# A decoder layer's second norm: its factor on the gate and up results, and the sampled states' stores between weight loads

## The chip, the cores and the metric

The kernel runs on one NeuronCore of a Trainium2 chip. The metric is the device time of one execution in microseconds (us). The engines named below are TensorE (PE in the profile; its weight loads are PEld), VectorE (DVE), ScalarE (ACT), GpSimd (POOL) and SyncE (SP), which here only issues DMAs.

## The reference

Two layers of a hybrid recurrent decoder run on 512 prompt tokens and 32 sampled tokens (8 sequences of 4). A layer projects the normed input, runs three kinds of recurrent heads, and then does what the change touches:

```python
def _rmsnorm(x, w):
    xf = x.astype(jnp.float32)
    return xf * lax.rsqrt(jnp.mean(xf * xf, axis=-1, keepdims=True) + EPS) * w.astype(jnp.float32)
...
    x = x + jnp.einsum('bte,ed->btd', mix, w_out)

    h2 = _rmsnorm(x, norm2_w).astype(dt)
    gate, up = jnp.split(jnp.einsum('btd,df->btf', h2, w_gate_up), 2, axis=-1)
    x = x + jnp.einsum('btf,fd->btd', jax.nn.silu(gate) * up, w_down)
    return x, C, n, m, S_gd, new_buf, S_hg
```

The model width is 1024, the feed-forward width 2816, everything is fp32. The layer's new recurrent states, of the prompt and of the samples, are outputs too.

## The kernel before

Activations stand with features on the 128 partitions and all 544 tokens on the free axis, so `m.x` is 8 tiles of 128x544 (`KT` = 8), and a token is a column. A product of two fp32 matrices is made of three matmul passes over operands split in a high and a low half (`three_passes`, L307 to L309): ACT writes the high half (a cast, L347 for weights, L410 for activations), DVE subtracts it from the operand to get the low half (L351, L414).

`output_phase` runs once per layer, in groups. A group is 512 output columns of a weight matrix: 8 weight slabs of 128x512 (one per tile of the contracted axis, `slot0` to `slot7`), each used by 24 matmuls of 272 tokens into the 8 PSUM banks (four column tiles by two halves of the tokens), so 192 matmuls. Groups 0 and 1 are the output projection (`OUT` = 2, weights `w_out`), groups 2 to 12 the gate and up columns (`UP` = 11, weights `w_gate_up`; banks 0 to 3 hold gate results, banks 4 to 7 up results), and then the down projection runs over 22 activation tiles, twice. There is one raw, one high and one low copy of each slab: the load of a slab's next group waits for the low half of the last, and its high half waits until PE has used the slab (`slabs.used`).

Every engine's queue is written out by hand, and waits are on semaphores:

- SP: the 16 loads of `w_out`, then the 17 stores of the sampled states (`store_states`, L923 to L931), then all loads of `w_gate_up` and `w_down`.
- DVE adds the results of group 0 to `m.x[0:4]` and those of group 1 to `m.x[4:8]` (`add`, L2977).
- The norm between group 1 and group 2: ACT squares the 8 tiles (`norm_square`, L366), DVE sums the squares (`norm_sum`, L380, 7 sums), PE sums over the partitions with a matrix of ones, one fp32 matmul for each half of the tokens, into banks 0 and 1 (`norm_total`, L387), and ACT makes the factor `rstd` with Ln and Exp (L395, L398). DVE then writes `h = x * w * rstd` (`norm_apply`, L423), and ACT and DVE split it.
- In the gate groups ACT applies Silu to banks 0 to 3 into `silu` (`gates`, L2919) and DVE multiplies it with banks 4 to 7 into `m.act` (`product`, L2985). A bank is free for the next group once it is read (`first_banks_read`, `last_banks_read`).
- `m.act` lies over memory that held the sampled states, so DVE waits for all their stores (`state_stored`) ahead of its loop over gate groups.

Of the kernel before, what the change touches and what calls it, by code (L numbers as in the profile page):

```python
# [27 lines left out]
P = 128  # L28
# [98 lines left out]
class Memory:  # L127


    def __init__(self, nc, stack, const_at, n_const):  # L130
        self.nc, self.stack = nc, stack
        self.words = nc.sbuf_bytes_remaining // 4 // 8 * 8 - 8
        self.arena = self.words - ARENA
        self.all = stack.enter_context(nc.sbuf_tensor("sbuf", [P, self.arena], F32))
        self.area, self.tensors = None, 0
        self.top = 0
        self.bank = [stack.enter_context(nc.psum_tensor(f"bank{i}", [P, 512], F32)) for i in range(8)]
        self.const = self.take(n_const)
# [4 lines left out]
        work = self.top  # L143
        self.mlF = self.take(4, TOK)
# [768 lines left out]
STORES = 16 * (4 * H + 1)  # L913


def store_states(sp, m, d, l, st, who, last_m, sig):

    one = bass.ds(l, 1)
    for h in range(H):
        odd = h % 2  # L920
        half, pair = slice(64 * odd, 64 * odd + 64), h // 2
        seqs = slice(odd, odd + 1) if who == "p" else slice(0, NSEQ)
        sp.dma_start(d[who + "_S"][one, :, h].rearrange("o b k v -> k (o b) v"), st["S_gd"][:, h]  # L923
                     ).then_inc(sig["state_stored"], 16)
        sp.dma_start(d[who + "_C"][one, :, h].rearrange("o b k v -> k (o b) v"),
                     st["C_ml"][half, pair, seqs, 0:DKM]).then_inc(sig["state_stored"], 16)
        sp.dma_start(d[who + "_n"][one, :, h].rearrange("o b (k x) -> k (o b) x", x=1),
                     st["C_ml"][half, pair, seqs, DKM:]).then_inc(sig["state_stored"], 16)
        sp.dma_start(d[who + "_H"][one, :, h].rearrange("o b k v -> k (o b) v"), st["S_hg"][half, pair, seqs]
                     ).then_inc(sig["state_stored"], 16)  # L930
    sp.dma_start(d[who + "_m"][one].rearrange("o b h -> (o b) h"), last_m  # L931
                 ).then_inc(sig["state_stored"], 16)


HALVES = tuple((odd, slice(64 * odd, 64 * odd + 64)) for odd in range(2))
# [1859 lines left out]
def output_phase(nc, m, d, l, st):  # L2795
# [2 lines left out]
    one = bass.ds(l, 1)  # L2798
    OUT, UP = D // 512, FF // 256
    DOWN0 = OUT + UP  # L2800
    silu, rstd = m.silu, m.rstd2

    spare = silu.rearrange("p (k x) n -> p k (x n)", k=2)
# [22 lines left out]
    with parts, phase(nc) as (sig, block):  # L2826
# [12 lines left out]
        def _(sp):  # L2839
            with sp.Fori(0, OUT) as j:  # L2840
                for k in range(KT):
                    slabs.load(sp, k, j, rows_of(d["w_out"], one, k, bass.ds(j * 512, 512)))
            store_states(sp, m, d, l, st, "s", m.mcol_s[DSEQ - 1:SAMP:DSEQ, :], sig)
            w = d["w_gate_up"].rearrange("l p (g n) -> l p g n", g=2)
            with sp.Fori(0, UP) as j:
                for k in range(KT):
# [6 lines left out]
            sp.wait_ge(sig["state_stored"], STORES)  # L2853

        @block.tensor
# [40 lines left out]
        def _(act):  # L2896
# [6 lines left out]

            def tile(e):
                if e == 0:
                    act.wait_ge(sig["last_banks_read"], 4 + 4 * (OUT + 1))
                elif e <= FT:

                    act.wait_ge(sig["last_banks_read"], 4 + 4 * DOWN0)
                if e >= KT:  # L2910

                    act.wait_ge(*spent(sig, e - 2))
# [1 line left out]

            def gates(g):
                for b in range(4):
                    act.wait_ge(sig["bank_done"], 8 * g + b + 1)
                    act.wait_ge(sig["last_banks_read"], 4 * g + b + 1)
                    act.activation(silu[:, b, :], m.bank[b][:, 0:HALF], ACT.Silu).then_inc(sig["first_banks_read"], 1)  # L2919

            for k in range(3):
                h.high(act, k, wait=False)
# [3 lines left out]
                    h.high(act, k + 3, wait=False)  # L2926
            for k in range(KT):
                high(k, 1)
            for k in range(6):
                high(k, 2)  # L2930
                if k >= 2:

                    t = k - 2
                    act.wait_ge(sig["first_banks_read" if t < 2 else "last_banks_read"], 4 + 2 * (t % 2) + 2)
                    norm_square(act, m, sig, t, sq[t])
            for t in range(4):
                act.wait_ge(sig["first_banks_read" if t < 2 else "last_banks_read"], 8 + 2 * (t % 2) + 2)
                norm_square(act, m, sig, 4 + t, sq[4 + t])
            nc.scalar.preload_act_table_set(EXP_LN)
            norm_rstd(act, m, sig, rstd)  # L2940
            for k in range(KT):
                h.high(act, k)
                if k < 2:
                    high(6 + k, 2)
            with act.Fori(OUT, DOWN0 - 1) as g:
                for k in range(6):
                    high(k, g + 1)
# [11 lines left out]
        def _(dve):  # L2959
            def low(s, n):  # L2960
                slabs.low(dve, s, n)
# [10 lines left out]
            def add(g, j):  # L2972

                for b in range(8):
# [2 lines left out]
                    dve.tensor_tensor(x, x, m.bank[b][:, 0:HALF], ALU.add  # L2977
                                      ).then_inc(sig["first_banks_read" if b < 4 else "last_banks_read"], 1)

            def product(g):  # L2980
                for b in range(4):
                    dve.wait_ge(sig["bank_done"], 8 * g + 4 + b + 1)
                    dve.wait_ge(sig["first_banks_read"], 4 * g + b + 5)
                    out = m.act[:, bass.ds(2 * (g - OUT) + b // 2, 1), HALF_OF[b % 2]]
                    dve.tensor_tensor(out.rearrange("p o n -> p (o n)"), silu[:, b, :], m.bank[4 + b][:, 0:HALF],  # L2985
                                      ALU.mult).then_inc(sig["last_banks_read"], 1)

            slabs.all_split(dve)
            dve.sem_inc(sig["first_banks_read"], 4)
            dve.sem_inc(sig["last_banks_read"], 4)  # L2990
            for k in range(3):
                h.low(dve, k)
            for k in range(KT):
# [5 lines left out]
            add(0, 0)  # L2999
            for k in (6, 7):  # L3000
                low(k, 1)
            for k in range(6):
                low(k, 2)
                if k >= 4:
                    norm_sum(dve, m, sig, k - 2, sq)
            add(1, 1)
            for t in range(4, KT + 1):
                norm_sum(dve, m, sig, t, sq)
            norm_apply(dve, m, sig, h, m.colw[:, 56:64], rstd, lambda k: low(6 + k, 2) if k < 2 else None, KT)
            dve.wait_ge(sig["state_stored"], STORES)  # L3010
            with dve.Fori(OUT, DOWN0 - 1) as g:
                for k in range(6):
                    low(k, g + 1)
                product(g)
                for k in (6, 7):
                    low(k, g + 1)
            for e in range(6):
                low_down(e)
            tile(0)
            product(DOWN0 - 1)  # L3020
            tile(1)
            down(low_down, tile, lambda g: add(g, g - DOWN0))
# [116 lines left out]
```

## Time and profile before

| | us |
|---|---|
| median of 3 runs (2002.43 to 2010.03) | 2008.43 |
| the profiled execution | 2008.11 |
| its span, first to last instruction | 2006.3 |
| TensorE matmul busy | 1795.3 (89%) |
| VectorE busy | 913.0 (46%) |
| ScalarE busy | 826.9 (41%) |
| GpSimd busy | 97.9 (5%) |

The mean granted TensorE clock was 0.931 of full speed. An engine's busy time is an average over stages of different kinds: the recurrences in the middle of a layer, and the projections, where TensorE is busy nearly without a break. The 1.8 us between the execution's time and its span lie outside the instructions.

### The profile page before, as it was taken

To read this page: it belongs to the slowest core of one execution; us is meant where nothing else is said; L and a number is where in the kernel's file an instruction comes from. 1 tells how busy PE (TensorE), PEld (TensorE's weight loads), DVE (VectorE), ACT (ScalarE), POOL (GpSimd) and SP (SyncE) were. 2 spreads that over 40 slices of the span, in tenths; PEclk is the share of its full clock that TensorE was granted. 3 is DMA by queue.
4 is the path that set the end of the run, shared out by engine and by line. 5 is a ranking of instruction groups with operands and counts; after the bars stand their busy time and mean duration, and the time that the engine had idled before them with its cause. 6 is when DMAs were issued, how large, how long until landed. Compare 5 with 4: busy or idle time off the path is not lost. (4 is left out here: it accounts for less than half of the span.)

```text
span 2006.3 us, 35901 instructions
## 1 busy us (share of the span) xinstructions
PE 1795.3 (89%) x13698; PEld 1712.8 (85%) x13698; DVE 913.0 (46%) x1960; ACT 826.9 (41%) x1850; POOL 97.9 (5%) x163
## 2 busy tenths in 40 slices
PE   5999968877889999999889997888789799999995
PEld 5999958766679999999889997787659799999995
DVE  4274267643553222244354733666543622223344
ACT  4235546543333333333242365555512533333332
POOL 0021010003000000000002011000300000000000
PEclk8999999987789999999989999999678899999997
DMA  4321000003463323322042210000309333233211
GB/s 170 92 86 64 1 5 1 1 1 72 114 118 90 89 85 88 105 80 74 5 144 81 75 43 4 1 1 1 72 1 162 108 89 89 85 87 116 69 37 45
DMA packets 128708, 132.84 MB, mean 66 GB/s; under 512 B 32630, under 2 KB 95522, under 8 KB 128584
## 3 DMA queue, kind: packets, MB, share of 16 engines
q1 hardware_dynamic: 128584, 131.22, 23.6%
q8 instruction: 73, 1.20, 0.3%
q14 instruction: 51, 0.42, 0.1%
HBM read 121.53 MB, written 9.66 MB: 65 GB/s over the span
## 5 line engine op out<-in xcount | busy, mean ns | idle before, releaser
L307 PE MATMUL bank<-arena 128*128 128x272 f32 (+4 forms) x3488 | 1014.7, 291 | 31.8 <-DVE arena L414 14.7
L309 PE MATMUL bank<-arena 128*128 128x272 f32 (+4 forms) x3488 | 1011.8, 290 | 0.0
L308 PE MATMUL bank<-arena 128*128 128x272 f32 (+4 forms) x3488 | 1007.5, 289 | 0.0
L307 PEld LDWEIGHTS bank<-arena 128*128 128x128 f32 (+1 forms) x3488 | 655.9, 188 | 38.8 <-issue 25.2
L308 PEld LDWEIGHTS bank<-arena 128*128 128x128 f32 (+1 forms) x3488 | 657.2, 188 | 3.0 <-issue 2.1
L309 PEld LDWEIGHTS bank<-arena 128*128 128x128 f32 (+1 forms) x3488 | 656.9, 188 | 0.9
L351 DVE TENSOR_TENSOR arena<-sbuf,arena 128x512 fp32r<-128x512 f32 x296 | 201.2, 689 | 342.3 <-ACT arena L347 342.2
L347 ACT CAST arena<-sbuf 128x512 fp32r<-128x512 f32 x296 | 180.7, 623 | 344.5 <-PE bank L309 304.8
L2969 DVE TENSOR_TENSOR arena<-sbuf,arena 128x544 fp32r<-128x544 f32 x88 | 63.8, 725 | 143.2 <-ACT arena L2913 143.2
L2913 ACT CAST arena<-sbuf 128x544 fp32r<-128x544 f32 x88 | 56.9, 647 | 163.2 <-PE bank L309 160.0
L347 ACT CAST arena<-arena 128x512 fp32r<-128x512 f32 (+1 forms) x128 | 77.8, 622 | 112.2 <-PE bank L309 104.9
L351 DVE TENSOR_TENSOR arena<-arena 128x512 fp32r<-128x512 f32 (+1 forms) x128 | 87.3, 701 | 80.2 <-ACT arena L347 79.8
L718 DVE COPY sbuf<-bank 128x260 f32<-128x260 f32 (+9 forms) x96 | 30.3, 371 | 118.3 <-PE bank L309 118.3
L2985 DVE TENSOR_TENSOR sbuf<-sbuf,bank 128x272 f32 (+1 forms) x88 | 32.8, 433 | 84.6 <-PE bank L309 81.8
L2033 PE MATMUL bank<-arena 128*128 128x128 f32 x384 | 55.8, 290 | 14.9 <-ACT arena L2268 14.5
L2033 PEld LDWEIGHTS bank<-arena 128*128 128x128 f32 x384 | 47.8, 195 | 21.5 <-ACT arena L2268 21.4
L2553 DVE COPY_PREDICATED arena<-sbuf,bank 128x256 f32<-128x256 uint32 x48 | 23.3, 486 | 88.7 <-PE bank L2033 88.7
L730 DVE SCALAR_TENSOR_TENSOR sbuf<-sbuf 128x512 f32<-128x512 f32 x72 | 57.7, 802 | 2.6
L1964 PE MATMUL bank<-sbuf,arena 128*128 128x128 f32 x272 | 43.7, 284 | 12.9 <-DVE arena L2553 4.8
L2025 PE MATMUL bank<-arena 128*128 128x128 f32 x384 | 51.4, 277 | 3.3 <-DVE arena L2488 2.0
L2025 PEld LDWEIGHTS bank<-arena 128*128 128x128 f32 x384 | 46.6, 192 | 5.1 <-ACT arena L2257 2.8
L2919 ACT ACT_TABLE_LOAD x20 | 25.7, 1283 | 55.9 <-PE bank L309 55.9
(371 smaller groups left out, 1851.8 us busy)
## 6 DMA issues: line engine op xcount, KB each, us to landing
sbuf<-in_w_gate_up SPq DMA_DIRECT2D x176, 256.0 KB, 3.1
arena<-in_w_in SPq DMA_DIRECT2D x96, 256.0 KB, 2.8
sbuf<-in_w_down SPq DMA_DIRECT2D x88, 256.0 KB, 2.6
arena<-in_w_in SPq DMA_DIRECT2D x32, 260.0 KB, 2.6
sbuf<-in_w_out SPq DMA_DIRECT2D x32, 256.0 KB, 4.3
sbuf<-in_state_gdn_S SPq DMA_DIRECT2D x8, 512.0 KB, 6.0
out_s_S<-sbuf SPq DMA_DIRECT2D x8, 512.0 KB
arena<-in_x_prompt SPq DMA_DIRECT2D x4, 512.0 KB, 7.7
```

Of the source, the lines that this page charges most:

```text
L307: pe.matmul(out, wH, hH, start=first, stop=False)
L308: pe.matmul(out, wH, hL, start=False, stop=False)
L309: return pe.matmul(out, wL, hH, start=False, stop=last)
L347: act.copy(self.highs[:, s, 0:width], self.raw[:, s, 0:width]).then_inc(self.sig[f"slot{s}_high"], 1)
L351: dve.tensor_tensor(self.lows[:, s, 0:width], self.raw[:, s, 0:width], self.highs[:, s, 0:width].bitcast(F32), ALU.subtract).then_inc(self ...
L730: dve.scalar_tensor_tensor(out=acc[b], in0=src, scalar=w, in1=acc[b], op0=ALU.mult, op1=ALU.add).then_inc(sig[f"conv{b}"], 1)
L1964: mm = pe.transpose(bank[:, base + k * P:base + (k + 1) * P], src(k), ident)
L2025: mm = pe.matmul(B0[:, h * T:(h + 1) * T], A[c % 2][:, h], x[:, h], start=True, stop=True)
L2033: mm = pe.matmul(B0[:, h * T:(h + 1) * T], Y[:, h], twice(p1[:, h]), start=True, stop=True)
L2913: act.copy(act_parts(e % FT)[0], m.act[:, e % FT]).then_inc(sig["act_high"], 1)
L2969: dve.tensor_tensor(low, m.act[:, e % FT], high.bitcast(F32), ALU.subtract).then_inc(sig["act_split"], 1)
L2985: dve.tensor_tensor(out.rearrange("p o n -> p (o n)"), silu[:, b, :], m.bank[4 + b][:, 0:HALF], ALU.mult).then_inc(sig["last_banks_read"], 1)
```

## The change

The norm's weight and its factor are taken apart. DVE writes `h = x * w` (`made`) as soon as a tile of `x` is final, without the factor; the factor, which belongs to a token and so to a column, is multiplied onto the gate and up results as they leave the banks (`scaled`): four instructions write the scaled gates into `silu`, four the scaled ups into `m.act`. Silu then works in place in `silu`, and `product` multiplies `silu` and `m.act` in SBUF, behind new semaphores `gate_silu` and `products`. PE's first gate group takes slabs 0 to 3 with banks 0 to 5 alone, puts the two ones-matmuls of the norm into banks 6 and 7, waits for both Ln (`rstd_ln`), makes up slabs 0 to 3 for banks 6 and 7, and goes on with slabs 4 to 7.

The stores of the sampled states are cut into one piece per head (`store_head`, four DMAs), and stand behind the loads of gate group 0 and between halves of the next two groups' loads. The first two gate groups' tiles of `m.act` lie over `mlF`, not over the states (`KEPT` = 2), so DVE's wait for the stores moves behind two rounds of its loop.

```diff
+            load_group(0, range(KT))
+            store_head(sp, d, l, st, "s", 0, sig)
+            load_group(1, range(4))
+            store_head(sp, d, l, st, "s", 1, sig)
+            load_group(1, range(4, KT))
+            store_head(sp, d, l, st, "s", 2, sig)
+            load_group(2, range(4))
+            store_head(sp, d, l, st, "s", 3, sig)
+            store_maxima(sp, d, l, "s", m.mcol_s[DSEQ - 1:SAMP:DSEQ, :], sig)
+            load_group(2, range(4, KT))
+            with sp.Fori(3, UP) as j:
+                load_group(j, range(KT))
...
+            EARLY, SPARE = 4, (6, 7)
...
+            for k in range(EARLY):
+                slabs.wait(pe, k, OUT)
+                pe.wait_ge(sig["h_split"], KT + k + 1)
+                part(k, range(6))
+            pe.wait_ge(sig["square_sum"], KT - 1)
+            for half in range(2):
+                pe.wait_ge(sig["last_banks_read"], 4 * OUT + SPARE[half] % 4 + 1)
+                pe.matmul(m.bank[SPARE[half]][:, 0:HALF], m.c("ones"), sq[0][:, HALF_OF[half]], start=True, stop=True
+                          ).then_inc(sig["total"], 1)
+            pe.wait_ge(sig["rstd_ln"], 2)
+            for k in range(EARLY):
+                part(k, SPARE)
+            for k in range(EARLY, KT):
...
+                part(k, range(8))
...
-            pe.wait_ge(sig["first_banks_read"], 4 + 4 * OUT)
-            norm_total(pe, m, sig, sq[0])
-            pe.wait_ge(sig["rstd_ln"], 2)
-            feature_group(pe, m, sig, slabs, h, OUT, OUT, h_base=KT)
+            first_gate_group(pe)
...
-                    act.wait_ge(sig["bank_done"], 8 * g + b + 1)
-                    act.wait_ge(sig["last_banks_read"], 4 * g + b + 1)
-                    act.activation(silu[:, b, :], m.bank[b][:, 0:HALF], ACT.Silu).then_inc(sig["first_banks_read"], 1)
+                    act.wait_ge(sig["first_banks_read"], 4 * g + b + 5)
+                    act.activation(silu[:, b, :], silu[:, b, :], ACT.Silu).then_inc(sig["gate_silu"], 1)
...
+            def made(k):
+                dve.tensor_scalar(m.hT[:, k], m.x[:, k], m.colw[:, 56 + k:57 + k], None, ALU.mult
+                                  ).then_inc(sig["h_made"], 1)
+
+            def scaled(g):
+                for b in range(4):
...
+                    dve.tensor_tensor(silu[:, b, :], m.bank[b][:, 0:HALF], rstd[:, HALF_OF[b % 2]], ALU.mult
+                                      ).then_inc(sig["first_banks_read"], 1)
+                for b in range(4):
...
+                    dve.tensor_tensor(out.rearrange("p o n -> p (o n)"), m.bank[4 + b][:, 0:HALF], rstd[:, HALF_OF[b % 2]],
+                                      ALU.mult).then_inc(sig["last_banks_read"], 1)
...
+                    dve.tensor_tensor(x, silu[:, b, :], x, ALU.mult).then_inc(sig["products"], 1)
...
-            norm_apply(dve, m, sig, h, m.colw[:, 56:64], rstd, lambda k: low(6 + k, 2) if k < 2 else None, KT)
-            dve.wait_ge(sig["state_stored"], STORES)
-            with dve.Fori(OUT, DOWN0 - 1) as g:
-                for k in range(6):
-                    low(k, g + 1)
-                product(g)
+            with dve.Fori(OUT, OUT + KEPT) as g:
+                gate_group(g)
+            dve.wait_ge(sig["state_stored"], STORES)
+            with dve.Fori(OUT + KEPT, DOWN0 - 1) as g:
+                gate_group(g)
```

PE's queue at the norm. `arena8` and `arena9` are the weight slabs' high and low halves, `arena10` and `arena11` those of `h`. Before, from the last matmuls of group 1 to the first of group 2:

```order
L307 MATMUL bank7<-arena10,arena8 128x272
L308 MATMUL bank7<-arena11,arena8 128x272
L309 MATMUL bank7<-arena10,arena9 128x272
L387 MATMUL bank0<-sbuf 128x272
L387 MATMUL bank1<-sbuf 128x272
L307 MATMUL bank0<-arena10,arena8 128x272
L308 MATMUL bank0<-arena11,arena8 128x272
L309 MATMUL bank0<-arena10,arena9 128x272
```

Now, at the ones-matmuls, which are L2905 in the changed file (its lines of the three passes are L308 to L310):

```order
L308 MATMUL bank5<-arena10,arena8 128x272
L309 MATMUL bank5<-arena11,arena8 128x272
L310 MATMUL bank5<-arena10,arena9 128x272
L2905 MATMUL bank6<-sbuf 128x272
L2905 MATMUL bank7<-sbuf 128x272
L308 MATMUL bank6<-arena10,arena8 128x272
L309 MATMUL bank6<-arena11,arena8 128x272
L310 MATMUL bank6<-arena10,arena9 128x272
```

The ones-matmuls moved from ahead of the group to behind its first 72 matmuls (4 slabs by 18).

DVE's queue from the low half of group 2's slab 5 on, towards the gate loop. Before:

```order
L351 TENSOR_TENSOR arena<-sbuf,arena 128x512
L380 TENSOR_TENSOR sbuf<-sbuf 128x544
L2977 TENSOR_TENSOR sbuf<-sbuf,bank 128x272 x8
L380 TENSOR_TENSOR sbuf<-sbuf 128x544 x5
L423 SCALAR_TENSOR_TENSOR sbuf<-sbuf 128x544 x2
L414 TENSOR_TENSOR arena<-sbuf,arena 128x544
L351 TENSOR_TENSOR arena<-sbuf,arena 128x512
```

Now (L352 is a weight's low half, L381 a sum of squares, L3044 the adds, L3048 `made`, L415 a low half of `h`):

```order
L352 TENSOR_TENSOR arena<-sbuf,arena 128x512
L381 TENSOR_TENSOR sbuf<-sbuf 128x544
L3044 TENSOR_TENSOR sbuf<-sbuf,bank 128x272 x8
L3048 TENSOR_SCALAR sbuf<-sbuf 128x544 x4
L415 TENSOR_TENSOR arena<-sbuf,arena 128x544 x4
L381 TENSOR_TENSOR sbuf<-sbuf 128x544 x5
L352 TENSOR_TENSOR arena<-sbuf,arena 128x512 x2
```

Between the adds and the five last sums of squares stand four `made` and four low halves of `h` now; the multiplication behind the factor (L423) is gone.

## Rows read from the trace of the kernel before

**Rows 1.** The page's first part: busy us, share of the span, instructions.

```profile
PE 1795.3 (89%) x13698; PEld 1712.8 (85%) x13698; DVE 913.0 (46%) x1960; ACT 826.9 (41%) x1850; POOL 97.9 (5%) x163
```

**Rows 2.** PE's longest wait: waiting line <- releaser: us in total, times, longest.

```profile
PE bank L387 <- DVE sbuf L380: 18.3, 4, 7.2
```

**Rows 3.** Timeline of layer 0's second norm: start us, us, engine, line, operation, idle before.

```profile
580.61 0.29 PE L309 MATMUL bank<-arena 128*128 128x272 f32 x1
...
586.30 0.72 DVE L380 TENSOR_TENSOR sbuf<-sbuf 128x544 f32<-128x544 f32 x1
587.17 2.15 PE L387 MATMUL bank<-sbuf 128*128 128x272 f32 x4 [6.27 <-DVE sbuf L380]
589.36 0.40 ACT L395 ACTIVATE sbuf<-bank 128x272 f32<-128x272 f32 x1 [0.51 <-PE bank L387]
592.96 0.56 PE L307 MATMUL bank<-arena 128*128 128x272 f32 x1 [3.64 <-DVE arena L414]
...
597.01 0.29 PE L307 MATMUL bank<-arena 128*128 128x272 f32 x1
```

**Rows 4.** The same places in layer 1.

```profile
1560.39 0.29 PE L309 MATMUL bank<-arena 128*128 128x272 f32 x1
1573.67 0.57 PE L307 MATMUL bank<-arena 128*128 128x272 f32 x1 [3.63 <-DVE arena L414]
...
1579.89 0.29 PE L307 MATMUL bank<-arena 128*128 128x272 f32 x1
```

**Rows 5.** Stretches: us, busy us of PE, PEld, DVE, ACT, POOL, granted clock, DMA, GB/s.

```profile
585.00:588.00 3.00, 0.83 (x2) 0.75 (x3) 1.99 (x3) 0.71 (x1) 0.00 (x0) 0.50 0.01 3
592.00:596.00 4.00, 3.04 (x13) 3.07 (x14) 4.00 (x7) 2.21 (x5) 0.00 (x0) 0.50 0.21 63
700.00:800.00 100.00, 100.00 (x796) 100.00 (x795) 28.05 (x49) 34.92 (x57) 0.00 (x0) 1.00 0.30 87
```

**Rows 6.** Timeline of DVE and ACT around the adds, layer 0.

```profile
554.10 3.09 DVE L2977 TENSOR_TENSOR sbuf<-sbuf,bank 128x272 f32<-128x272 f32 x8 [1.98 <-PE bank L309]
574.28 1.92 ACT L347 CAST arena<-sbuf 128x512 fp32r<-128x512 f32 x3 [16.86 <-DMA sbuf<-in_w_gate_up]
580.85 2.87 DVE L2977 TENSOR_TENSOR sbuf<-sbuf,bank 128x272 f32<-128x272 f32 x8
583.64 3.38 DVE L380 TENSOR_TENSOR sbuf<-sbuf 128x544 f32<-128x544 f32 x5
```

**Rows 7.** Durations: a line's instructions (min/median/max ns); six squares of the final norm.

```profile
L727 DVE TENSOR_SCALAR sbuf<-sbuf x24: 478/481/1241, 112.1 to 1145.5; 128x512 f32<-128x512 f32 x24
...
1977.67 3.40 ACT arena L366 x6
```

**Rows 8.** Two short breaks of PE in the input projections, and the stretches behind them.

```profile
133.39 0.36 PE L307 MATMUL bank<-arena 128*128 128x272 f32 x1 [2.09 <-ACT sbuf L573]
1115.18 0.36 PE L307 MATMUL bank<-arena 128*128 128x272 f32 x1 [2.09 <-ACT sbuf L573]
...
133.40:135.00 1.60, 1.60 (x13) 1.60 (x14) 1.26 (x6) 1.60 (x7) 0.00 (x0) 1.00 0.44 137
1117.00:1119.00 2.00, 2.00 (x10) 2.00 (x10) 0.86 (x2) 0.06 (x1) 0.00 (x0) 0.50 0.18 46
```

**Rows 9.** Timeline of one gate group's end, and of the last one's, with what follows.

```profile
642.58 1.48 DVE L2985 TENSOR_TENSOR sbuf<-sbuf,bank 128x272 f32 x4 [3.92 <-PE bank L309]
...
859.84 1.57 DVE L2985 TENSOR_TENSOR sbuf<-sbuf,bank 128x272 f32<-128x272 f32 x4 [2.87 <-ACT sbuf L2919]
862.12 0.72 DVE L2969 TENSOR_TENSOR arena<-sbuf,arena 128x544 fp32r<-128x544 f32 x1 [0.71 <-ACT arena L2913]
```

**Rows 10.** SP's queue in layer 0: first and last of 17 stores, the loads behind.

```profile
539.17 0.42 SPq L923 DMA_DIRECT2D out_s_S<-sbuf  x1
...
565.09 0.76 SPq L931 DMA_DIRECT2D out_s_m<-sbuf  x1
566.28 249.12 SPq L342 DMA_DIRECT2D sbuf<-in_w_gate_up  x88
```

More of the change, by code:

```diff
@@ L2853, in _, with first_gate_group, part @@
             sp.wait_ge(sig["state_stored"], STORES)
+        def first_gate_group(pe):
+            EARLY, SPARE = 4, (6, 7)
+            def part(k, banks):
+                for b in banks:
+                    t, half = b // 2, b % 2
+                    if k == 0:
+                        pe.wait_ge(sig["first_banks_read" if b < 4 else "last_banks_read"], 4 * OUT + b % 4 + 1)
+                    tile = slice(t * P, (t + 1) * P)
+                    mm = three_passes(pe, m.bank[b][:, 0:HALF], slabs.highs[:, k, tile], slabs.lows[:, k, tile],
+                                      h.highs[:, k, HALF_OF[half]], h.lows[:, k, HALF_OF[half]], k == 0, k == KT - 1)
+                    if k == KT - 1:
+                        mm.then_inc(sig["bank_done"], 1)
+                    elif b == 7:
+                        mm.then_inc(slabs.used(k), 1)
+            for k in range(EARLY):
[11 more added lines that the diff above has]
+            for k in range(EARLY, KT):
+                slabs.wait(pe, k, OUT)
+                pe.wait_ge(sig["h_split"], KT + k + 1)
+                part(k, range(8))
         @block.tensor
@@ L2928, in _, with moving @@
                 high(k, 1)
+            def moving(k):
+                if k < KT - 1:
+                    act.wait_ge(slabs.used(k), 1 + OUT)
+                else:
+                    act.wait_ge(sig["bank_done"], 8 * OUT)
+                h.high(act, k)
             for k in range(6):
                 high(k, 2)
-                if k >= 2:
-                    t = k - 2
+                if k < 4:
+                    moving(k)
+                    t = k
                     act.wait_ge(sig["first_banks_read" if t < 2 else "last_banks_read"], 4 + 2 * (t % 2) + 2)
                     norm_square(act, m, sig, t, sq[t])
-            for t in range(4):
-                act.wait_ge(sig["first_banks_read" if t < 2 else "last_banks_read"], 8 + 2 * (t % 2) + 2)
-                norm_square(act, m, sig, 4 + t, sq[4 + t])
+            for t in range(4, KT):
+                moving(t)
+                norm_square(act, m, sig, t, sq[t])
             nc.scalar.preload_act_table_set(EXP_LN)
[L2940 to L2944, printed above, removed]
+            for half in range(2):
+                act.wait_ge(sig["total"], half + 1)
+                act.activation(rstd[:, HALF_OF[half]], m.bank[6 + half][:, 0:HALF], ACT.Ln, scale=1.0 / D, bias=EPS
+                               ).then_inc(sig["rstd_ln"], 1)
+            act.wait_ge(sig["rstd_ln"], 2)
+            act.activation(rstd, rstd, ACT.Exp, scale=-0.5).then_inc(sig["rstd"], 1)
+            for k in (6, 7):
+                high(k, 2)
             with act.Fori(OUT, DOWN0 - 1) as g:
@@ L3001, in _ @@
                 low(k, 1)
+            dve.wait_ge(sig["first_banks_read"], 8)
+            dve.wait_ge(sig["last_banks_read"], 8)
+            for k in range(4):
+                made(k)
             for k in range(6):
                 low(k, 2)
+                if k < 4:
+                    h.low(dve, k, KT)
                 if k >= 4:
@@ L3006, in _, with gate_group @@
             add(1, 1)
+            for k in range(4, KT):
+                dve.wait_ge(sig["first_banks_read" if k < 6 else "last_banks_read"], 8 + 2 * (k % 2) + 2)
+                made(k)
+            for k in range(4, KT):
+                h.low(dve, k, KT)
             for t in range(4, KT + 1):
                 norm_sum(dve, m, sig, t, sq)
-            norm_apply(dve, m, sig, h, m.colw[:, 56:64], rstd, lambda k: low(6 + k, 2) if k < 2 else None, KT)
-            dve.wait_ge(sig["state_stored"], STORES)
-            with dve.Fori(OUT, DOWN0 - 1) as g:
+            for k in (6, 7):
+                low(k, 2)
+            dve.wait_ge(sig["rstd"], 1)
+            def gate_group(g):
                 for k in range(6):
                     low(k, g + 1)
-                product(g)
+                scaled(g)
                 for k in (6, 7):
                     low(k, g + 1)
+                product(g)
+            with dve.Fori(OUT, OUT + KEPT) as g:
[3 more added lines that the diff above has]
+                gate_group(g)
             for e in range(6):
@@ L3019, in _ @@
             tile(0)
+            scaled(DOWN0 - 1)
             product(DOWN0 - 1)
```

57 lines of the change are left out of this document (33 added, 24 removed).

## The prediction

> **What bounds the kernel now.** I read the page's busy shares first: PE is busy 89% of the span, about twice as much as any other engine [rows 1], so time is won where PE stands idle or runs slowly. The list of PE's waits comes next. At its head stands the ones-matmul of a norm, L387, that waits for the sums of squares: 18.3 us in four waits, the longest 7.2 us [rows 2]. Two of the four are the second norm of a layer, which the change takes apart, so the timelines there are the third view.
>
> I call the end of the output projection's group 1 T0: its last matmul's start plus one matmul's pitch. The pitch is 100 us / 796 = 0.1256 us where PE runs without a break at full clock [rows 5]. In layer 0 T0 is 580.61 + 0.13 = 580.74, and the gate group's first matmul starts at 592.96 [rows 3]: a hole of 12.22 us. Meanwhile the granted clock falls to 0.50, the lower level, 1.2 GHz, and it is still there at 592 to 596 [rows 5]. So the first 18 matmuls, from 592.96 to 597.01, take 4.05 us instead of 18 x 0.1256 = 2.26: 1.79 us lost. In layer 1 the hole is 1573.67 - 1560.52 = 13.15, and 27 matmuls take 1579.89 - 1573.67 = 6.22 instead of 3.39: 2.83 lost [rows 4]. The norm costs 14.01 + 15.98 = **30.0 us**. Inside a run of groups there is nothing to win: PE is busy 100.00 of 100.00 us [rows 5].
>
> **The change, part by part.**
>
> *PE starts the gate group at T0.* Tiles 0 to 3 of `x` are final with group 0's adds, which start at 554.10 and take 3.09 us [rows 6], 23 us before T0. Their `made`, high and low halves stand between the weight halves of group 2, one set per slab; these come at PE's pace of 24 x 0.1256 = 3.01 us a slab, and DVE has two instructions in each such step. The gate weights that ACT waited 16.86 us for, until 574.28 [rows 6], were behind the stores [rows 10] and stand ahead of them now, so all four sets are there before T0. PE goes on for 4 x 18 = 72 matmuls, 9.04 us. I cost these at nothing new: they are the group's own.
>
> *The factor's chain beside them.* (a) The adds of group 1 were held up by late weight halves and began only at 580.85 [rows 6]; now they run in step with the banks, as in group 0, where they ended at 557.19, 0.57 after that group's end (T0 - 192 x 0.1256 = 556.62). (b) Four `made`: the nearest row is a tensor-scalar of 512 columns, 0.481 us [rows 7], 0.51 for 544; the first ends at T0 + 1.08. (c) ACT alternates a cast and a square, eight in all; six squares take 3.40 us, a pitch of 0.55 [rows 7]. From T0 + 1.13 on, the last cast ends at 1.13 + 6 x 0.55 + 0.65 = T0 + 5.08. (d) DVE's last low half of `h` starts there, about 0.7 us, then five sums in 3.38 [rows 6]: T0 + 9.2. (e) The hand to PE took 587.17 - 587.02 = 0.15 [rows 3], so the ones-matmuls start at T0 + 9.35, PE having waited 0.3. (f) From there to the second Ln took 589.36 - 587.17 = 2.19 at the lower clock [rows 3]; at the full one I take half, 1.10 (ends: 1.10 and 2.19). (g) That Ln takes 0.40, the hand back 0.15, and the first matmul behind a wait 0.1 more than its pitch. Sum of what PE loses: 0.3 + 1.10 + 0.40 + 0.15 + 0.1 = **2.05 us a layer, 4.1 in all**.
>
> *Exp and weight slabs 6 and 7.* Their casts stand behind the Exp now: Exp, two casts and a low half, four instructions of about 0.7 us like the squares, casts and sums of [rows 6, 7], behind the second Ln's end at T0 + 10.85, so about T0 + 13.7; PE wants slab 6 at T0 + 11.1 + 3.0 + 2 x 3.01 = T0 + 20. Free.
>
> *Evacuation.* DVE does eight multiplications from banks in each group, and four in SBUF, for four before. From a bank they take 1.48 us for four in the loop, 0.35 each after the first [rows 9], under the 3 x 0.1256 = 0.38 us in which PE finishes a bank. So they keep step, and end about 0.5 us after a group's end; PE wants bank 7 again 7 x 0.38 = 2.6 us after it. Covered, with 2 us to spare. Silu's reads from SBUF instead of a bank have no row of their own; the SBUF products neither. I bound each by 0 and by the 0.43 of the first bank product, off PE's path while that spare lasts.
>
> *Into the down projection* the spare does not last. Before, the last group's products ended at 861.41, and the second activation tile's low half at 862.84 [rows 9]. PE wants that tile one slab after the group's end. That end lies about 0.5 before the products', at 860.9, so 863.9, 1.1 us of slack. Now four more products, 4 x 0.37 = 1.5, stand in between: a wait of **0.4 us a layer, 0.8 in all** (ends 0 and 1.5).
>
> *Stores.* They take SP from 539.17 to 565.85, 26.7 us, for 17 DMAs [rows 10], about 6.6 a head. A head now stands ahead of four loads that PE wants 20 to 35 us later: slabs 0 to 3 of group 3 can be loaded from about T0 - 19 on and are used from T0 + 26. DVE's new wait for the stores comes behind two gate groups, about T0 + 52, and the last head is issued by about T0 + 30. Nothing, while these margins hold.
>
> Sum: 30.0 - 4.1 - 0.8 = 25.1. Against the profiled execution's own time, 2008.11 - 25.1 = **1983.0 us**. That execution is 0.3 under the median of the runs.
>
> **The rivals.**
>
> *The clock falls in the new break (B).* The break at 133.39 and the one at 1115.18 are equal, 2.09 us, and PE was in full run ahead of both; behind the first the granted clock is 1.00, behind the second 0.50 [rows 8]. The new break is shorter (0.3, then about 0.65 us idle, with ones-matmuls between), which speaks against a fall, but a break does not decide it alone. Price by the rows: 1.8 to 2.8 us a layer, 1987.6 if in both.
>
> [...]
>
> *The chain is late (C).* If ACT's and DVE's steps do not overlap, the chain is the one of before, 587.17 - 580.74 = 6.43, plus 4 x 0.51 + 4 x 0.55 + 4 x 0.7 = 7.0: PE waits 13.4 - 9.04 = 4.4 instead of 0.3, and the clock falls: 1983.0 + 8.2 + 4.6 = 1995.8. For it speaks that 12 instructions are put ahead of the sums; against, that in the final norm squares went at 0.55 with sums beside them [rows 7].
>
> *Weights are late (D).* The 16.86 us wait [rows 6] shows what loads behind stores can do. With margins of some 20 us, all 26.7 us of stores would have to go ahead at a bad place; if PE then stands one head's 6.6 us a layer and runs on at the lower clock, 1983.0 + 2 x (6.6 + 2.3) = 2000.8, which is the price I use.
>
> The Trainium skill's DMA: Bandwidth & Descriptors, section Queues, rings and completion order, says that an engine takes one ring's descriptors in order, which speaks against stores between loads. By it the loads behind a head would land about 6.6 us later; the margins here are wider.
>
> *Slower: evacuation becomes the bound (E).* In the loop each scaled multiplication has three waits with register values behind it, for two at the product before. Bank 0 is done 7 x 0.38 = 2.65 ahead of the group's end, and 0.1 goes to the hand-over; with a pitch of p the eighth ends 8p - 2.55 after the group's end, and PE wants bank 7 at 2.65: a cost of 8p - 5.2 a group from p = 0.65 on. Over 22 groups it takes back all 25.1 from p = 0.79 on; at 0.85, 1983.0 + 22 x 1.6 = 2018. Against it: 0.35 in the same loop [rows 9].
>
> *Nothing comes forward (F).* PE finds tiles 0 to 3 unsplit or the weights not there at T0, and the hole stays: 2008.
>
> **How the numbers follow.** Forecast 0.62, B 0.18, C 0.09, D 0.04, E 0.04, F 0.03. The forecast's own range is 1979 to 1986. Upwards B and half of C belong inside 8 in 10: 1991. Downwards: no wait at all in (e) and none at the down projection give 1981.6, and single runs of before went down 6 us from their median; 1977. About 0.5%, 10 us, is what a measurement of this kernel can tell from no change: faster than 1998 are the forecast, B and C, 0.89; D and F lie within it, 0.07; E is slower, 0.04.
>
> **What would show it.** The profile after should have L387's successor start about 9.3 us behind T0, not 6 to 7 with PE idle; PE idle under 1.5 us at each second norm; granted clock 1.00 in the 10 us behind it; PE's waits for L380 down from 18.3 to about 5 us (the first norms stay); the multiplications out of banks in step with PE, with no wait of a matmul for DVE's bank reads in the loop; no wait of ACT for gate weights in groups 2 to 5. The forecast is wrong if PE's wait for the sums is over 2 us, if PE waits at each group, or if clocks of 0.50 stand behind the new break.

## The result, and the profile after

The changed kernel takes 1974.73 us (median of 4 runs, 1972.98 to 1977.35); the kernel before took 2006.31 beside it (median of 4, with one run more than the table above has). The ratio is 0.9844, interval 0.982 to 0.9868: faster. The forecast was 1983.0 in a range of 1977 to 1991, so the direction is right and the time lies 2.3 us below the range. The profiled execution of the new kernel took 1977.35, with a span of 1975.5 and a mean granted clock of 0.943 (before: 2008.11, 2006.3 and 0.931).

The page's first part after, which answers to [rows 1]:

```profile
PE 1780.4 (90%) x13698; PEld 1697.2 (86%) x13698; DVE 974.2 (49%) x2136; ACT 831.0 (42%) x1850; POOL 97.3 (5%) x163
```

DVE has 2136 instructions for 1960: eight multiplications more in each of 11 groups and two layers make the 176, and 61 us of work. PE has the same 13698 matmuls and is 15 us less busy, at a mean granted clock of 0.943 for 0.931.

PE's waits (waiting line <- releaser: us in total, times, longest), which answer to [rows 2]. Lines stand some lower in the new file: L387 is L388, L380 is L381, L307 is L308.

```profile
PE bank L388 <- DVE sbuf L381: 5.7, 2, 3.5
...
PE bank L308 <- ACT sbuf L3006: 1.0, 2, 0.5
PE bank L308 <- DVE arena L3036: 0.8, 2, 0.4
```

The wait for the sums has two places left, the first norm of each layer; the second norm's two are gone from it. What is new is small: 0.5 us a layer for the second Ln (L3006), and 0.4 a layer at the down projection (L3036).

PE at layer 0's second norm (start us, us, engine, line, operation, idle before), against [rows 3]; then the same place in layer 1, against [rows 4]:

```profile
586.10 0.29 PE L310 MATMUL bank<-arena 128*128 128x272 f32 x1
586.35 1.18 PE L2905 MATMUL bank<-sbuf 128*128 128x272 f32 x4
588.02 0.39 PE L308 MATMUL bank<-arena 128*128 128x272 f32 x1 [0.49 <-ACT sbuf L3006]
...
1552.09 0.29 PE L310 MATMUL bank<-arena 128*128 128x272 f32 x1
1552.34 1.18 PE L2905 MATMUL bank<-sbuf 128*128 128x272 f32 x4
1554.01 0.39 PE L308 MATMUL bank<-arena 128*128 128x272 f32 x1 [0.49 <-ACT sbuf L3006]
```

The hole of 12.22 us (13.15 in layer 1) is a break of 588.02 - 586.23 = 1.79, in which the ones-matmuls run for 1.18. T0 in layer 0 is 586.10 + 0.13 - 72 x 0.1256 = 577.19.

The stretches behind it (us, busy us of PE, PEld, DVE, ACT, POOL, granted clock, DMA, GB/s), with 200 us of gate groups, against [rows 5]:

```profile
586.00:588.00 2.00, 1.54 (x8) 0.85 (x6) 0.30 (x1) 0.80 (x2) 0.00 (x0) 1.00 0.04 8
588.00:592.00 4.00, 3.98 (x31) 3.98 (x32) 1.64 (x3) 3.97 (x6) 0.00 (x0) 1.00 0.11 18
...
600.00:800.00 200.00, 200.00 (x1591) 200.00 (x1590) 83.36 (x174) 74.73 (x120) 0.00 (x0) 1.00 0.37 96
```

The clock stays at full behind the break (0.50 before), and in the gate groups PE has no gap at all.

DVE's chain to the sums in layer 0, and ACT's Ln, against [rows 6]:

```profile
574.71 3.09 DVE L3044 TENSOR_TENSOR sbuf<-sbuf,bank 128x272 f32<-128x272 f32 x8 [1.35 <-PE bank L310]
577.72 1.74 DVE L3048 TENSOR_SCALAR sbuf<-sbuf 128x544 f32<-128x544 f32 x4
...
582.27 0.73 DVE L415 TENSOR_TENSOR arena<-sbuf,arena 128x544 fp32r<-128x544 f32 x1 [0.37 <-ACT arena L411]
582.91 3.38 DVE L381 TENSOR_TENSOR sbuf<-sbuf 128x544 f32<-128x544 f32 x5
...
587.12 0.86 ACT L3006 ACTIVATE sbuf<-bank 128x272 f32<-128x272 f32 x2 [3.02 <-PE bank L2905]
```

One gate group's evacuation in the loop (L3056 gates, L3061 ups, L3069 products), against [rows 9], and the down projection's first wait:

```profile
601.04 1.52 DVE L3056 TENSOR_TENSOR sbuf<-bank,sbuf 128x272 f32<-128x272 f32 x4 [2.25 <-PE bank L310]
602.48 1.53 DVE L3061 TENSOR_TENSOR sbuf<-bank,sbuf 128x272 f32 x4
...
605.13 1.49 DVE L3069 TENSOR_TENSOR sbuf<-sbuf 128x272 f32 x4
...
848.65 0.39 PE L308 MATMUL bank<-arena 128*128 128x272 f32 x1 [0.38 <-DVE arena L3036]
```

To see where the time went I cut the span at SP's first load or store of each phase and compare phase by phase. The two output phases are the only ones that the change touches:

| us | before | after | difference |
|---|---|---|---|
| output phase, layer 0 | 473.4 | 461.3 | -12.1 |
| output phase, layer 1 | 471.7 | 458.1 | -13.6 |
| both | 945.1 | 919.4 | **-25.7** |
| all that the change does not touch | 1061.2 | 1056.1 | **-5.1** |
| span | 2006.3 | 1975.5 | -30.8 |

The forecast was 25.1, and the changed phases gave 25.7. What was not forecast are 5 us in phases whose instructions are the same in both kernels. The experiments had two questions: are these 5 us an effect of the change or of the execution, and do the 25.7 come by the steps of the prediction?

### The profile page after: what moved, and what is told of

The parts are those of the page before. It is cut to its first block and busy times, and to the rows that moved or that the text cites. A ratio compares the mean times of both kernels' runs of the same rounds, so it can differ in the third digit from the quotient of the medians.

```text
span 1975.5 us, 36241 instructions
## 1 busy us (share of the span) xinstructions
PE 1780.4 (90%) x13698; PEld 1697.2 (86%) x13698; DVE 974.2 (49%) x2136; ACT 831.0 (42%) x1850; POOL 97.3 (5%) x163
## 5 line engine op out<-in xcount | busy, mean ns | idle before, releaser
L308 PE MATMUL bank<-arena 128*128 128x272 f32 (+4 forms) x3488 | 1011.0, 290 | 26.4 <-DVE arena L352 13.1
L310 PE MATMUL bank<-arena 128*128 128x272 f32 (+4 forms) x3488 | 1008.3, 289 | 0.0
L308 PEld LDWEIGHTS bank<-arena 128*128 128x128 f32 (+1 forms) x3488 | 652.2, 187 | 33.2 <-issue 16.5
L310 PEld LDWEIGHTS bank<-arena 128*128 128x128 f32 (+1 forms) x3488 | 653.2, 187 | 0.9
L352 DVE TENSOR_TENSOR arena<-sbuf,arena 128x512 fp32r<-128x512 f32 x296 | 201.0, 689 | 298.0 <-ACT arena L348 298.0
L3036 DVE TENSOR_TENSOR arena<-sbuf,arena 128x544 fp32r<-128x544 f32 x88 | 63.8, 725 | 141.7 <-ACT arena L2970 141.7
L352 DVE TENSOR_TENSOR arena<-arena 128x512 fp32r<-128x512 f32 (+1 forms) x128 | 87.2, 701 | 77.2 <-ACT arena L348 76.8
L3056 DVE TENSOR_TENSOR sbuf<-bank,sbuf 128x272 f32<-128x272 f32 x88 | 33.7, 439 | 47.6 <-PE bank L310 47.6
L2975 ACT ACTIVATE sbuf<-sbuf 128x272 f32<-128x272 f32 x88 | 33.5, 432 | 48.2 <-DVE sbuf L3056 48.2
```

Of the source, the lines that this page charges most:

```text
L308: pe.matmul(out, wH, hH, start=first, stop=False)
L310: return pe.matmul(out, wL, hH, start=False, stop=last)
L352: dve.tensor_tensor(self.lows[:, s, 0:width], self.raw[:, s, 0:width], self.highs[:, s, 0:width].bitcast(F32), ALU.subtract).then_inc(self ...
L3036: dve.tensor_tensor(low, m.act[:, e % FT], high.bitcast(F32), ALU.subtract).then_inc(sig["act_split"], 1)
L3056: dve.tensor_tensor(silu[:, b, :], m.bank[b][:, 0:HALF], rstd[:, HALF_OF[b % 2]], ALU.mult).then_inc(sig["first_banks_read"], 1)
```

## The experiments

Output phases below are both layers' together, from each kernel's profiled execution. "The rest" is the span without them.

### Both kernels once more

Nothing is edited; each of the two kernels ran again.

> The kernel before once more, unchanged. In the two profiles the two output phases together are 25.7 us shorter after the change (473.4 + 471.7 = 945.1 before, 461.3 + 458.1 = 919.4 after), as forecast (25.1), but the rest of the program, which the change does not touch, is 5.0 us shorter too. Theory (chance): the rest varies between executions by falls of the granted clock, so here the output phases take 945 +- 2 again, while the rest may lie anywhere from 1055 to 1062. Rival (systematic): the rest of the kernel before is slower by about 5 us in each execution, so it is 1061 again, +- 1.

> The changed kernel once more, unchanged. Theory (chance): output phases 919 +- 2 again; the rest anywhere from 1055 to 1062; against the kernel before, the median over more executions lies near -26 us (ratio 0.987). Rival (systematic): the rest is 1056 +- 1 again and the ratio stays near 0.9845 (-31 us).

| | median us (runs) | output phases | rest |
|---|---|---|---|
| before, first execution | | 945.1 | 1061.2 |
| before, again | 2002.52 (12) | 948.9 | 1051.0 |
| after, first execution | | 919.4 | 1056.1 |
| after, again | 1974.84 (5) | 919.8 | 1053.2 |

Further runs of the kernel before, beside these: 2002.41, median of 26, from 1992.05 to 2007.14. Before again to them: 1.0003 (0.9989 to 1.0018); after again to them: 0.9868 (0.9847 to 0.989). The rest of the unchanged kernel came out 10.2 us shorter than in its first execution, shorter even than after's. So the 5 us belong to the execution; that they are a lasting effect of the change falls. The medians agree: they differ by 2002.41 - 1974.84 = 27.6 us, and the output phases, on average 947.0 in the two executions of before and 919.6 in those of after, by 27.4, which leaves nothing for the rest. The output phases of before missed the expected 945 ± 2 upward. Its layer 1 shows why. SP there (first, longest and last of its stores, and the loads behind), then ACT and PE:

```profile
1508.21 0.42 SPq L923 DMA_DIRECT2D out_s_S<-sbuf  x1
...
1515.41 4.94 SPq L929 DMA_DIRECT2D out_s_H<-sbuf  x1
...
1538.12 0.76 SPq L931 DMA_DIRECT2D out_s_m<-sbuf  x1
1539.30 6.30 SPq L342 DMA_DIRECT2D sbuf<-in_w_gate_up  x2
```

```profile
1548.12 0.62 ACT L347 CAST arena<-sbuf 128x512 fp32r<-128x512 f32 x1 [21.90 <-DMA sbuf<-in_w_gate_up]
...
1562.55 2.15 PE L387 MATMUL bank<-sbuf 128*128 128x272 f32 x4 [12.86 <-DVE sbuf L380]
```

The same 17 stores took 1538.88 - 1508.21 = 30.7 us for 26.7 in [rows 10], ACT waited 21.90 us for gate weights for 16.86 in [rows 6], and PE stood 12.86 us before the ones-matmuls where it had stood 6.3 and 7.2. The old norm's price is no constant; the new one's was the same in both executions (919.4, 919.8).

### The stores alone

The kernel before with the change's SP order and the later wait of DVE, and the old norm.

```diff
-            store_states(sp, m, d, l, st, "s", m.mcol_s[DSEQ - 1:SAMP:DSEQ, :], sig)
...
+            load_group(0, range(KT))
+            store_head(sp, d, l, st, "s", 0, sig)
+            load_group(1, range(4))
...
-            dve.wait_ge(sig["state_stored"], STORES)
-            with dve.Fori(OUT, DOWN0 - 1) as g:
...
+            with dve.Fori(OUT, OUT + KEPT) as g:
+                gate_group(g)
+            dve.wait_ge(sig["state_stored"], STORES)
+            with dve.Fori(OUT + KEPT, DOWN0 - 1) as g:
+                gate_group(g)
```

> The kernel before with the stores of the sampled states between the weight loads and DVE's wait for them moved, but with the old norm. If the weights' lateness held up the adds of group 1, these now run in step with the banks and the sums end at T0 + 3.9 instead of 6.3 (layer 0) and 7.2 (layer 1): 5.8 us in all, 939 for the output phases, and up to 4.6 more if the clock does not fall in the shorter break: 945 to 935. Rival: the norm's chain is bound by the squares and sums themselves and the stores' place is worth nothing alone: 945.

1994.65 us (12 runs), ratio 0.9961 (0.9945 to 0.9977), output phases 937.4. DVE's adds and sums in layer 0, and then PE's next matmuls, with the ones-matmuls of layer 1 as the last row:

```profile
576.30 3.09 DVE L3002 TENSOR_TENSOR sbuf<-sbuf,bank 128x272 f32<-128x272 f32 x8 [1.34 <-PE bank L310]
579.31 3.38 DVE L381 TENSOR_TENSOR sbuf<-sbuf 128x544 f32<-128x544 f32 x5
```

```profile
582.84 1.16 PE L388 MATMUL bank<-sbuf 128*128 128x272 f32 x4 [3.92 <-DVE sbuf L381]
587.62 0.57 PE L308 MATMUL bank<-arena 128*128 128x272 f32 x1 [3.63 <-DVE arena L415]
...
1558.73 2.15 PE L388 MATMUL bank<-sbuf 128*128 128x272 f32 x4 [3.92 <-DVE sbuf L381]
```

The adds start while PE still works on the last banks; in [rows 6] they started behind T0. So step (a) of the prediction is shown by itself: with the stores out of the way of the weight loads, DVE no longer has weight halves to catch up. That is worth 7.7 us (945.1 to 937.4; 7.8 by the ratio), as the theory had it, and the rival (945) falls. The break stays, now 3.92 + 3.63 us of idle time with the ones-matmuls between.

### The norm alone

The changed kernel with all 17 stores ahead of the gate loads again.

```diff
+            store_states(sp, m, d, l, st, "s", m.mcol_s[DSEQ - 1:SAMP:DSEQ, :], sig)
...
-            load_group(0, range(KT))
-            store_head(sp, d, l, st, "s", 0, sig)
-            load_group(1, range(4))
...
+            with sp.Fori(0, UP) as j:
+                for k in range(KT):
```

> The changed kernel with the stores back in one piece ahead of the gate weights. If the two parts need each other, ACT gets the weights at about T0 - 6.5, the adds start only about T0 + 1.8 and the factor's chain is late by 4 to 5 us a layer, with the clock falling in the longer break: output phases 928 to 933. Rival: the parts are independent and the stores' place costs only what it costs in the kernel before (6 us or less): 920 to 925.

1991.05 us (9 runs), ratio 0.9951 (0.9933 to 0.997), output phases 932.1. The timeline of ACT and DVE in layer 0, then PE's new wait (both layers) and layer 0's timeline of PE, with a stretch behind the wait; L2892 are the ones-matmuls here:

```profile
570.81 0.62 ACT L348 CAST arena<-sbuf 128x512 fp32r<-128x512 f32 x1 [16.50 <-DMA sbuf<-in_w_gate_up]
...
580.41 2.86 DVE L3031 TENSOR_TENSOR sbuf<-sbuf,bank 128x272 f32<-128x272 f32 x8
```

```profile
PE bank L308 <- DVE sbuf L3031: 7.2, 2, 4.0
```

```profile
580.98 0.57 PE L308 MATMUL bank<-arena 128*128 128x272 f32 x1 [3.20 <-DVE sbuf L3031]
592.63 1.08 PE L2892 MATMUL bank<-sbuf 128*128 128x272 f32 x4
```

```profile
582.00:584.00 2.00, 2.00 (x11) 2.00 (x10) 2.00 (x6) 0.23 (x1) 0.00 (x0) 0.50 0.30 102
```

The weights are late, the low halves of weights and of `h` run up to the adds, and PE's first gate group waits up to 4.0 us for the banks that the adds still have to read. The time is the expected one, but the wait stands at another place than expected: not before the ones-matmuls, which wait for nothing, but at the start of the group, 7.2 us in both layers, and the matmuls behind it lose another 2.6 and 2.3 us at the lower clock. That is 12.1 of the 12.5 us above the changed kernel.

Alone the two parts give 7.7 and 13.0 us, together 25.7. The base matters here: from before again's 948.9 the two would be 11.5 and 16.8 and nearly add up to the 29.1 that before again and after again lie apart. The ratios of the runs do not hang on one execution, and by them the parts give 7.8 and 9.8 us alone and 26.4 together. So the rival that they are independent (920 to 925) falls: the norm's early start needs a DVE that has no weight halves left to write when the banks are done, and only the interleaved stores bring the weights early enough for that.

### Less work ahead of the ones-matmuls

How many slabs PE multiplies before it needs the sums is one number. Four are 9.04 us; three are 6.8, two 4.5.

```diff
-            EARLY, SPARE = 4, (6, 7)
+            EARLY, SPARE = 3, (6, 7)
```

> The changed kernel with two weight slabs instead of four ahead of the norm's sum (36 matmuls, 4.5 us of cover instead of 9.0). Theory (the cover pays for the chain, which ends at T0 + 9.1 whatever PE does): PE waits 4.6 us more at each norm, and if a break of that length lets the clock fall, 2 to 3 us more go behind it: output phases 919.6 + 9.2 = 928.8, up to 934.5 with the clock. Rival (the sums are late because PE's early matmuls hold up ACT or DVE, so with less of them they end earlier): under 925.

> The same with three slabs (54 matmuls, 6.8 us). Theory: PE waits 2.3 us more at each norm, output phases 919.6 + 4.6 = 924.2, up to 929 if the clock falls behind a break of 2.3 us (behind the breaks of 2.09 us it fell in one of two). Rival as for two slabs: under 922.

Two slabs: 1988.24 us (5 runs), ratio 0.9924 (0.9897 to 0.9951), output phases 934.4. Three: 1988.22 (4 runs), 0.9903 (0.9867 to 0.994), 930.05. PE's ones-matmuls in layer 0 with two slabs, with three, and the stretches behind the latter:

```profile
582.92 2.18 PE L2905 MATMUL bank<-sbuf 128*128 128x272 f32 x4 [4.48 <-DVE sbuf L381]
```

```profile
586.96 2.18 PE L2905 MATMUL bank<-sbuf 128*128 128x272 f32 x4 [2.22 <-DVE sbuf L381]
```

```profile
587.00:590.00 3.00, 2.51 (x5) 1.50 (x6) 0.00 (x0) 1.19 (x3) 0.00 (x0) 0.50 0.00 0
590.00:594.00 4.00, 4.00 (x20) 4.00 (x20) 2.04 (x4) 3.72 (x6) 0.00 (x0) 0.55 0.19 51
594.00:598.00 4.00, 4.00 (x34) 4.00 (x33) 1.53 (x3) 1.24 (x2) 0.00 (x0) 1.00 1.02 269
```

The second slab less puts 4.48 - 2.22 = 2.26 us more of idle time before the ones-matmuls, a slab's 18 matmuls: the sums come at their own time, whatever PE does meanwhile, so the chain's 9.2 us was a true bound, and the rival (under 925, under 922) falls. Two slabs lie inside the theory's range, three 1 us above it. The clock fell behind 2.22 us of idle time too, in both layers, and the ones-matmuls take 2.18 us for 1.18. Three slabs cost 930.05 - 919.6 = 10.4 us: 2 x 2.1 of added idle time, and 6.2 are left for the clock. Of these the rows give 2.8 a layer, 1.0 in the ones-matmuls and 1.8 in the first 16 matmuls behind them. This is what rival B describes, at the upper end of its price of 1.8 to 2.8. The rows are of one execution; the four runs with three slabs lie between 1980.34 and 1992.61 us, all above the changed kernel's median.

### Evacuation made twice as long

In the changed kernel DVE reads every bank of the gate groups twice, the first result into memory that nobody reads, so its eight multiplications a group are sixteen.

```diff
+            def again(g, b):
+                dve.wait_ge(sig["spare"], 8 * (g - OUT) + 8)
+                dve.tensor_tensor(m.hT[:, b, 0:HALF], m.bank[b][:, 0:HALF], rstd[:, HALF_OF[b % 2]], ALU.mult
+                                  ).then_inc(sig["spare"], 1)
...
+                    again(g, b)
                     dve.tensor_tensor(silu[:, b, :], m.bank[b][:, 0:HALF], rstd[:, HALF_OF[b % 2]], ALU.mult
...
+                    again(g, 4 + b)
```

> The changed kernel in which DVE reads every gate and up bank twice (once into memory that nobody reads), 16 reads a group for 8: the price of a slow evacuation. Theory by the formula of the prediction, with 0.36 us a read: the last read ends 16 x 0.36 - 2.55 = 3.2 us after a group's end, PE wants bank 7 at 2.65, so PE waits some 0.6 us in each of 22 groups: +12 us. Rival: PE's waits are hidden (nothing, because the matmuls' own order leaves more room), +0 to 3; or the late Silu and products pile up, over +20.

2006.19 us (10 runs), ratio 1.0005 (0.9985 to 1.0024), output phases 947.6, that is 28 more than the changed kernel, where the formula of rival E gave 12. DVE's last reads of a group (L3053 is the added one, L3068 the up results), the matmuls that start behind them, and PE's wait at the down projection, with a stretch behind it in layer 0:

```profile
684.02 0.43 DVE L3068 TENSOR_TENSOR sbuf<-bank,sbuf 128x272 f32 x1
684.36 0.43 DVE L3053 TENSOR_TENSOR sbuf<-bank,sbuf 128x272 f32<-128x272 f32 x1
684.71 0.43 DVE L3068 TENSOR_TENSOR sbuf<-bank,sbuf 128x272 f32 x1
```

```profile
684.50 0.40 PE L308 MATMUL bank<-arena 128*128 128x272 f32 x1
684.73 0.29 PE L309 MATMUL bank<-arena 128*128 128x272 f32 x1
...
685.19 0.40 PE L308 MATMUL bank<-arena 128*128 128x272 f32 x1
```

```profile
PE bank L308 <- DVE arena L3036: 4.4, 2, 2.2
```

```profile
866.00:868.00 2.00, 2.00 (x11) 2.00 (x10) 2.00 (x4) 2.00 (x5) 0.00 (x0) 0.50 0.58 208
```

PE restarts behind each of the last reads, and a restart's first matmul holds the next one up by 0.1 more than a pitch (684.73 - 684.50 = 0.23). From one group's first read to the next's it is 25.2 us for 24.17 in the changed kernel, a loss of 1.03 where the formula, which counts the last bank alone, gave 0.6. Ten passages a layer from one group into the next make 20.6, and the longer wait at the down projection (2.2 for 0.4) 3.6. Behind that wait the clock fell in both layers, which the matmuls that follow pay with 1.5 us a layer, 3.0. That is 27.2 of the 28. The experiment's second rival had the size (over 20), and its late products stand at one place only, the down projection. Rival E's mechanism is real, and at twice the reads it takes back all that the change gave. The changed kernel is not near it: its reads have a pitch of 0.36 us (1.52 for four, above), and PE is busy 200.00 of 200.00 us.

### The two new waits covered

PE gets slab 4's part for banks 0 to 5 between the ones-matmuls and its wait for Ln, and in the last gate group the second activation tile's low half stands ahead of the last products.

```diff
+            slabs.wait(pe, EARLY, OUT)
+            pe.wait_ge(sig["h_split"], KT + EARLY + 1)
+            part(EARLY, range(6))
             pe.wait_ge(sig["rstd_ln"], 2)
...
             scaled(DOWN0 - 1)
-            product(DOWN0 - 1)
             tile(1)
+            product(DOWN0 - 1)
```

> The changed kernel with the two waits that are left taken away: slab 4's 18 matmuls for banks 0 to 5 stand between the ones-matmuls and the wait for Ln (0.5 us idle a layer), and in the last gate group DVE makes the low half of activation tile 1 ahead of the products, ACT waiting for the tile's own products instead of all (0.4 us a layer). Theory: output phases 919.6 - 1.8 = 917.8. Rival: the wait at the down projection moves to the next tiles and comes back: 918.6 or more.

1973.85 us (6 runs), ratio 0.9848 (0.982 to 0.9876), output phases 916.1. Both waits are gone from PE's list, and PE goes on behind the ones-matmuls without an idle time:

```profile
583.67 1.18 PE L2905 MATMUL bank<-sbuf 128*128 128x272 f32 x4
584.49 0.49 PE L308 MATMUL bank<-arena 128*128 128x272 f32 x1
```

The phases are 3.5 us shorter than after's, of which the two waits explain about 2.2; the rest stays open. By the runs' time it can't be told from the changed kernel (1974.73 and 1974.84). What is left to win at this place is that small.

## Why the prediction was right, and where it was wrong

**The gain, term by term.** All from layer 0; layer 1's break is the same to 0.01 us.

| step | forecast | measured |
|---|---|---|
| (a) adds end | T0 + 0.57 | 577.80, T0 + 0.61 |
| (b) one `made` | 0.51 us | about 0.4 (1.74 for four) |
| (d) last low half of `h` ends | T0 + 5.8 | 583.00, T0 + 5.81 |
| (d) sums end | T0 + 9.2 | 586.29, T0 + 9.10 |
| (e) ones-matmuls start | T0 + 9.35 | 586.35, T0 + 9.16 |
| (f, g) from there to the second Ln's end | 1.50 us | 587.98 - 586.35 = 1.63 |
| break of PE, a layer | 2.05 us | 1.79 + 0.1 = 1.89 |
| wait at the down projection, a layer | 0.4 us | 0.4 |
| evacuation, by a gate group | 0 | 0 (200.00 of 200.00) |
| both phases | 25.1 us | 25.7 |

The shorter `made` brought nothing, since ACT's casts ended the chain, as (c) had it (last cast T0 + 5.05, forecast 5.08). The margins of the weights held: in the groups behind, ACT's longest wait for gate weights was 2.4 us, and PE's list shows none for it. The prediction said there would be no such wait at all; that detail was wrong, at no cost.

**The rivals.** B did not happen in the two executions of the changed kernel, and did in that with one slab less, where PE has no work left until the sums are there. C (ACT's and DVE's steps not overlapping) falls with the table. D (weights late) did not happen; the norm alone shows what it costs. E is real with twice the reads, and its formula gave less than half of what it cost there. F falls with the first timeline.

**The step that failed is the base of the sum, and with it the low end of the range.** The sum began at 2008.11, because that execution lay 0.3 under the median of the three runs shown. Twenty-six more runs have their median at 2002.41 and eighteen others at 2004.03 (1998.12 to 2014.3): the base stood 4 to 6 us above the kernel's usual time. From 2002.41 the same sum gives 1977.3, inside the range; the measured 1974.84 beside those runs makes the gain 27.6, not 25.1. So of the 8.2 us between 1983.0 and 1974.84 the base has 5.7 and the gain 2.5. Two things are in this. First, the profiled execution held lower clocks in phases that the change leaves alone, and these 5 us were counted as the kernel's own. The untouched phases ran between 1051 and 1061 us in ten executions of eight kernels. Of the 5.1, 2.4 are layer 0's recurrence (194.8 us, in before again 189.1; after 192.4), whose granted clock in one stretch (before, then before again) is

```profile
356.14:436.14 80.00, 67.39 (x480) 63.17 (x479) 49.02 (x149) 40.95 (x157) 2.63 (x6) 0.88 0.00 1
```

```profile
355.59:435.59 80.00, 66.14 (x500) 61.73 (x498) 50.71 (x160) 42.78 (x171) 2.63 (x6) 0.94 0.01 1
```

and 2.1 are layer 1's short break at 1115.18 of [rows 8], which the prediction read for the clock and did not price in the base. Second, the price of the old norm, 30.0 us, was one execution's too; with the stores at 30.7 us it was about 4 us more (948.9 against 945.1). From 945.1 the changed phases gained 25.7, from the mean of both executions of before 27.4. The low end allowed 6 us for single runs and nothing for either of these, on a median of three. Its own two allowances, 1981.6 and 6 us below that, give 1975.6 and not 1977; the measured 1974.73 lies below this too.

One thing stays open. Behind layer 1's break the clock fell in all three profiled executions with the old norm (before, before again, the stores alone) and in one of seven with the new one. If that is more than chance, some 2.4 us in an untouched phase are the change's after all, in a way that no run here shows; the medians, 27.6 for 27.4 in the output phases, speak against it, on two executions of each kernel.

## What to carry to other kernels

A factor that belongs to a result's columns need not stand ahead of a matmul: multiply it on where results leave PSUM anyway, and use the time this frees for as much independent matmul work as the factor's chain is long, counted instruction by instruction; one slab too few brought the clock down and cost 10 us. Ask of each part whether the other feeds it: an early start was worth 13 us until the loads that it needs were moved ahead of the stores, then 25.7. And before subtracting a gain from one execution, split it in phases and ask how much of the others varies; a median of three runs was 4 to 6 us off here, more than every error in the sum.

## What the runs showed of the hardware

The same break of PE has two outcomes. In the input projections PE stands 2.09 us for ACT once a layer, after full run and with the same instructions in all kernels. Of these 20 breaks in ten executions the clock fell behind five, and the phase is about 2.4 us longer when it does (layer 1: 239.5 to 240.0 against 236.9 to 237.9). The stretch from 1.8 us behind layer 1's break, in before again and in after:

```profile
1109.80:1111.80 2.00, 2.00 (x12) 2.00 (x12) 0.81 (x2) 0.01 (x1) 0.00 (x0) 0.57 0.22 48
```

```profile
1101.05:1103.05 2.00, 2.00 (x18) 2.00 (x17) 0.87 (x2) 0.51 (x2) 0.00 (x0) 1.00 0.23 46
```

Behind 2.22 us before the ones-matmuls (three slabs) and behind 2.20 us at the down projection (every bank read twice) it fell in both layers. Behind 3.92 us, with the stores alone, the ones-matmuls still ran at full clock in layer 0 (1.16 us) and at the lower one in layer 1 (2.15). Behind the new break, where the ones-matmuls come first and then 0.49 us of idle time, it fell in neither layer of the two executions of the changed kernel. The Trainium skill's page TensorE: Matmul & The Clock Gate, section HAM oscillation, describes a kernel in which each wait for a DMA is longer than the burst of matmuls ahead of it and sends the clock back every time. Its rule does not settle the breaks here, which are shorter than the run of matmuls ahead of them: the clock fell behind all of 2.20, 2.22 and 4.48 us, behind 5 of the 20 of 2.09, and not behind the new break. So a wait of some 2 us has to be counted as one that may cost the clock or not. The kernel's own time spreads over 1992 to 2014 us; such falls and the stores' time below are what the traces show of this spread, and they do not add up to all of it.

Seventeen stores in front of loads (3 MB together) are no fixed price either: 26.7 us in one execution and 30.7 in another, and ACT waited 16.9 and 21.9 us for the loads behind them. With the stores cut in heads between loads, ACT's longest wait for gate weights was 2.4 us in the changed kernel and at most 2.8 in the other runs with this order (the two waits covered).
